# Four Pool instructions of two k chunks for the low part of each weight tile, in place of one of eight

## The chip, the cores and the metric

The kernel runs on one core of a Trainium2 chip. The metric is the device time of one execution in microseconds (us). The kernel before takes 2274.39 us, the median of three runs (2272.96 to 2277.73).

## The reference

The reference is one inference step of a decoder trunk with two layers. Each layer takes 528 prompt rows (16 meta tokens and 512 tokens) and 32 sample rows (8 sequences of 4) through the same weights:

```python
z = x @ w_in                       # q, k, v, indexer q/k/w, conv inputs, gates
attn = top-k attention             # prompt: keys chosen by an indexer
                                   # sample: the same over a paged cache of 2048 keys
cy = short convolution of cg * h
mix = (sigmoid(ga) * (attn @ w_oa) + sigmoid(gb) * ((bg * cy) @ w_ob)) @ w_o
x = layernorm(ALPHA * x + mix)
hdn = square(relu(x @ w_up))       # 1024 -> 4096
x = layernorm(ALPHA * x + hdn @ w_down)
```

All is fp32. What matters here is how the large products with weights are made.

## The kernel before

Each weight matrix is cut into tiles of 1024 rows by 128 columns, held in SBUF as 128 partitions x 8 k chunks x 128. There are 145 such tiles in a layer. fp32 accuracy comes from splitting each operand into a high part in the type fp32r and a low part, which is the rest: a product is WH·high + WL·high + WH·low, three matmuls per k chunk (`pair_products`, L659, for a tile over two halves of the rows, and `products`, L641, for one half).

A tile goes through four engines:

- SyncE loads it into the staging buffer ST0 or ST1, which alternate, as soon as the tile before in that buffer has its low part (`load`, L448, waits for `lo_done`).
- ScalarE casts it into WH (`high`, L1218), as soon as it is loaded and TensorE is through with the slot (`mm_done`), and counts `hi_done`.
- Pool (GpSimd) subtracts: WL = ST - WH (`rest`, L524), and counts `lo_done`.
- TensorE waits for `lo_done` of the tile, then makes all its matmuls (`unit`, L647; `half_unit`, L666).

Most stages alternate two slots for WH and WL. Where the rows are worked on in two halves (the start of a layer, the output projection, the first and the last group of the MLP), there are six slots, so tiles are made ahead.

The order of the work on each engine is written out by hand. On Pool it is a sequence of `rest` calls, with DMA issues of the paged attention between them: `gather(j)` (L570) issues four indirect DMAs that bring cache pages into KVB, after a wait until TensorE is through with the buffer.

VectorE's work between the products matters as well. A LayerNorm is made for two halves of the rows: the squares in SQ are summed (`ln_squares_sum`, L1801, lines L1805 and L1806, the last sum into SS), TensorE sums SS over the partitions for the variance (`half_var`, L688), and later X is scaled and split, with AXl as low part (`ln_scale`, L1813). In the MLP, MT holds relu of the up projection; VectorE squares it (L2245) and makes the low part AHl of the hidden rows (L2246), which the down projection waits for. After the attention, `split` casts MT into AHh (L1784) and makes AHl (L1785). BB is the gated convolution branch (L2142), and QIh the high part of the indexer's queries (L1861).

Of the kernel before, what the change touches and what calls it, by code (L numbers as in the profile page):

```python
# [12 lines left out]
F32 = mybir.dt.float32  # L13
# [5 lines left out]
ALU = mybir.AluOpType  # L19
# [5 lines left out]
KC = DM // P  # L25
# [206 lines left out]
def trunk_program(nc, a):  # L232
    with ExitStack() as ctx:

        def sb(name, shape, dt):
            return ctx.enter_context(nc.sbuf_tensor(name, shape, dt))
# [62 lines left out]
        ST = [sb(f"ST{s}", [P, KC, P], F32) for s in range(2)]  # L299
        WH = [sb(f"WH{s}", [P, KC, P], F32R) for s in range(2)]  # L300
        WL = [sb(f"WL{s}", [P, KC, P], F32R) for s in range(2)]
# [78 lines left out]
        def sem(name):  # L380
            return ctx.enter_context(nc.semaphore(name))
# [3 lines left out]
        lo_done = [sem(f"lo_done{s}") for s in range(2)]  # L385
# [137 lines left out]
        def _(pool):  # L523
            def rest(s, n, slot):  # L524
                pool.wait_ge(hi_done[s], n + 1)
                pool.tensor_tensor(WL[slot][:, :, :], ST[s][:, :, :], WH[slot][:, :, :].bitcast(F32),  # L526
                                   ALU.subtract).then_inc(lo_done[s], 1)

            def p1_rest(l, j):
                rest(j % 2, l * USES[j % 2] + j // 2, P1_SLOT[j])  # L530
# [5 lines left out]
            for l in range(DEPTH):  # L536
# [23 lines left out]
                with pool.Fori(0, 4 * (CONV + 1)) as i:  # L560
                    for s in range(2):
                        rest(s, l * USES[s] + i + phase_use(s, QH), s)
                with pool.Fori(0, 4) as i:
                    for s in range(2):
                        rest(s, l * USES[s] + i + phase_use(s, CONV), s)
# [1795 lines left out]
```

## Time and profile before

| | |
|---|---|
| median of three runs | 2274.39 us |
| the profiled execution's own time | 2281.04 us |
| its span | 2279.2 us |
| TensorE matmul busy | 2185.4 us (96%) |
| VectorE busy | 1253.8 us (55%) |
| ScalarE busy | 833.3 us (37%) |
| Pool busy | 849.2 us (37%) |
| Pool's subtractions for WL | 290, 705.7 us together |
| mean granted TensorE clock | 0.987 |

The span is from the first to the last instruction of the profiled execution. An engine's busy time is the time in which it ran an instruction, waits left out. The granted clock is a share of full speed.

### The profile page before, as it was taken

What the parts mean: (1) busy time and instruction counts of PE and PEld (TensorE: products, weight loads), DVE (VectorE), ACT (ScalarE), POOL (GpSimd) and SP (SyncE); (2) the same over time, 40 slices, a digit from 0 to 9 for tenths busy, and PEclk for the clock granted to TensorE, in tenths of its full rate; (3) what the DMA queues carried; (4) which work ended last, traced back from release to release, by engine and by line L of the source; (5) the groups of instructions that cost most, each with busy time, mean ns of one, the idle gap of its engine ahead of it and who ended that gap; (6) DMA issues with size and microseconds to landing.
All of it is one profiled execution on the core that took longest, in us unless ns stands there. A gap on an engine that the chain in (4) does not pass through costs nothing.

```text
span 2279.2 us, 44182 instructions
## 1 busy us (share of the span) xinstructions
PE 2185.4 (96%) x17087; PEld 2043.4 (90%) x17087; DVE 1253.8 (55%) x2163; ACT 833.3 (37%) x1503; POOL 849.2 (37%) x448
## 2 busy tenths in 40 slices
PE   7999999999899999999999999999998999999997
PEld 7989899977699999999999889999776989999996
DVE  2889566575466513222577985565835672223146
ACT  4244344434413513222343443444443253223133
POOL 4423222246434233433542222222564532434340
PEclk9999999999999999999999999999999999999998
DMA  4432222258723122223333222222685322232331
GB/s 142 143 86 72 56 66 59 63 176 273 245 83 103 57 80 86 83 83 87 116 108 96 81 77 56 66 56 66 224 295 176 101 85 65 83 92 83 90 104 40
DMA packets 331211, 239.48 MB, mean 105 GB/s; under 512 B 10648, under 2 KB 310920, under 8 KB 331064
## 3 DMA queue, kind: packets, MB, share of 16 engines
q1 hardware_dynamic: 303768, 152.85, 23.7%
q0 software_dynamic: 21248, 77.07, 9.7%
q10 hardware_dynamic: 6048, 7.48, 1.0%
q8 instruction: 106, 1.74, 0.3%
q14 instruction: 41, 0.34, 0.0%
HBM read 232.42 MB, written 4.96 MB: 104 GB/s over the span
## 4 chain that ended last, share of the span: by engine, by line
PE 83%; DVE 6%; DMA 3%; ACT 3%; issue 2%; POOL 2%; SPq 1%; ACTq 0%; DVEq 0%; POOLq 0%
PE PS L662 61%; PE PS L643 9%; PE PS L1025 2%; PE PB L932 2%; PE PB L905 2%; DMA KVB<-in_cache_k_dram,IDXH 2%; PE PB L1039 1%; POOL KVB L574 1%; PE PB L785 1%; DMA KVB<-in_cache_v_dram,IDXH 1%; PE PB L1089 1%; DVE SQ L1805 1%; PE PB L917 1%; DVE X L1798 1%; PE PB L820 1%
## 5 line engine op out<-in xcount | busy, mean ns | idle before, releaser
L526 POOL TENSOR_TENSOR WL<-ST,WH 128x1024 fp32r<-128x1024 f32 x290 | 705.7, 2435 | 1255.4 <-ACT WH L1221 1255.0
L1221 ACT CAST WH<-ST 128x1024 fp32r<-128x1024 f32 x290 | 303.4, 1048 | 795.1 <-PE PS L662 647.9
L662 PE MATMUL PS<-AXh,WH 128*128 128x280 f32 (+2 forms) x2656 | 576.9, 299 | 4.5 <-ACT GE L1553 4.5
L662 PE MATMUL PS<-AXl,WH 128*128 128x280 f32 (+2 forms) x2656 | 555.9, 291 | 0.0
L662 PE MATMUL PS<-AXh,WL 128*128 128x280 f32 (+2 forms) x2656 | 554.7, 290 | 0.0
L662 PEld LDWEIGHTS PS<-AXh,WH 128*128 128x128 f32 x2656 | 417.5, 189 | 15.6 <-issue 13.5
L662 PEld LDWEIGHTS PS<-AXl,WH 128*128 128x128 f32 x2656 | 422.2, 189 | 0.0
L662 PEld LDWEIGHTS PS<-AXh,WL 128*128 128x128 f32 x2656 | 420.5, 189 | 0.0
L662 PE MATMUL PS<-AHh,WH 128*128 128x280 f32 (+1 forms) x1152 | 243.8, 293 | 3.5 <-DVE AHl L2246 3.5
L662 PE MATMUL PS<-AHl,WH 128*128 128x280 f32 (+1 forms) x1152 | 240.9, 290 | 0.0
L662 PE MATMUL PS<-AHh,WL 128*128 128x280 f32 (+1 forms) x1152 | 240.2, 290 | 0.0
L2245 DVE TENSOR_TENSOR MT<-MT 128x560 f32<-128x560 f32 (+3 forms) x76 | 99.3, 1307 | 232.4 <-ACT AHh L1688 211.9
L662 PEld LDWEIGHTS PS<-AHh,WH 128*128 128x128 f32 x1152 | 181.7, 189 | 4.5 <-DVE AHl L2246 4.0
L662 PEld LDWEIGHTS PS<-AHl,WH 128*128 128x128 f32 x1152 | 183.1, 189 | 0.0
L662 PEld LDWEIGHTS PS<-AHh,WL 128*128 128x128 f32 x1152 | 182.0, 189 | 0.0
L2205 DVE TENSOR_TENSOR X<-X,PS 128x560 f32 (+5 forms) x60 | 36.8, 614 | 190.6 <-PE PS L662 165.7
L643 PE MATMUL PS<-AXh,WH 128*128 128x280 f32 (+1 forms) x416 | 126.0, 303 | 11.4 <-DVEq L1750 5.0
L643 PE MATMUL PS<-AXl,WH 128*128 128x280 f32 (+1 forms) x416 | 122.0, 293 | 0.0
L643 PE MATMUL PS<-AXh,WL 128*128 128x280 f32 (+1 forms) x416 | 121.9, 293 | 0.0
L643 PE MATMUL PS<-AHh,WH 128*128 128x280 f32 (+1 forms) x384 | 114.1, 297 | 3.8 <-issue 3.8
L643 PE MATMUL PS<-AHl,WH 128*128 128x280 f32 (+1 forms) x384 | 111.9, 291 | 0.0
L643 PE MATMUL PS<-AHh,WL 128*128 128x280 f32 (+1 forms) x384 | 111.7, 291 | 0.0
(296 smaller groups left out, 3161.5 us busy)
## 6 DMA issues: line engine op xcount, KB each, us to landing
ST<-in_w_in_dram SPq DMA_DIRECT2D x114, 512.0 KB, 3.8
ST<-in_w_up_dram SPq DMA_DIRECT2D x64, 512.0 KB, 4.0
ST<-in_w_down_dram SPq DMA_DIRECT2D x64, 512.0 KB, 3.5
ST<-in_w_conv_out_dram SPq DMA_DIRECT2D x16, 512.0 KB, 3.6
ST<-in_w_attn_out_dram SPq DMA_DIRECT2D x16, 512.0 KB, 4.4
ST<-in_w_o_dram SPq DMA_DIRECT2D x16, 512.0 KB, 3.6
XIN<-in_x_prompt_dram ACTq DMA_DIRECT2D x4, 512.0 KB, 7.7
o_y_dram<-NAT ACTq DMA_DIRECT2D x3, 512.0 KB, 2.7
```

The lines of the kernel that those rows point to most:

```text
L526: pool.tensor_tensor(WL[slot][:, :, :], ST[s][:, :, :], WH[slot][:, :, :].bitcast(F32), ALU.subtract).then_inc(lo_done[s], 1)
L574: pool.indirect_dma_start(KVB[j % 2][b4][:].rearrange("p t d -> p (t d)"), None, rows, bass.IndirectOffsetOnAxis(ap=IDXH[:, c, 4 * g + b4: ...
L643: mm = pe.matmul(out, x[:, k, :], y[:, k, r0:r1], start=(k == 0 and y is hi and x is WH[slot]), stop=(k == KC - 1 and y is lo))
L662: mm = pe.matmul(out[:, h, 0:w], x[:, k, :], y[:, k, r0 + w * h:r0 + w * h + w], start=(k == 0 and y is hi and x is WH[slot]), stop=(k == ...
L785: mm = pe.matmul(PB[0:n, sc_bank(2 * p + odd) + k0 // 512, 0:k1 - k0], x[hp, c0:c0 + n], y[hp, k0:k1], start=(i == 0), stop=(i == 2))
L820: tr = pe.transpose(PB[:, t % 2, P * i:P * i + P], IKB[g][:, j, tok:tok + 2, :].rearrange("p t d -> p (t d)"), ident[:, :])
L905: mm = pe.matmul(bank, q, KT[:, n, k0:k1], start=False, stop=True)
L932: mm = pe.matmul(PB[:, 3, 0:m], VN[0:k1, kt, HD * n:HD * n + HD], PPT[j % 2][0:k1, m * kt:m * kt + m], start=(kt == 0), stop=(kt == keys(r ...
L1025: tr = pe.transpose(bank[:, P * j:P * j + P], KVB[c % 2][b4][:, j, HD * n:HD * n + HD], ident[:, :])
L1221: act.copy(WH[slot][:, :, :], ST[s][:, :, :]).then_inc(hi_done[s], 1)
L2205: return dve.tensor_tensor(x, x, z, ALU.add)
L2245: own.link(dve.tensor_tensor(h, h, h, ALU.mult))
```

## The change

In `rest`, the one subtraction over all eight k chunks becomes four subtractions over two k chunks each. The first carries the wait for `hi_done`, the last counts `lo_done`.

```diff
             def rest(s, n, slot):
                 pool.wait_ge(hi_done[s], n + 1)
-                pool.tensor_tensor(WL[slot][:, :, :], ST[s][:, :, :], WH[slot][:, :, :].bitcast(F32),
-                                   ALU.subtract).then_inc(lo_done[s], 1)
+                for k in range(0, KC, 2):
+                    e = pool.tensor_tensor(WL[slot][:, k:k + 2, :], ST[s][:, k:k + 2, :], WH[slot][:, k:k + 2, :].bitcast(F32),
+                                           ALU.subtract)
+                e.then_inc(lo_done[s], 1)
```

The lines behind it move down by two: the subtraction is L527 after, the gathers are L576 in place of L574. The instructions of TensorE, VectorE, ScalarE and SyncE stay the same and in the same order.

Pool in the paged attention, from the end of one gather of cached values to the first subtraction of the attention output, before (KVB_53 to KVB_60 are the page buffers, WL the low part in slot 0 or 1):

```order
L574 DMA KVB_56<-in_cache_v_dram,IDXH 128x1024
L526 TENSOR_TENSOR WL<-ST,WH 128x1024 [waits hi_done0]
L574 DMA KVB_57<-in_cache_v_dram,IDXH 128x1024 [waits pv_mm]
L574 DMA KVB_58<-in_cache_v_dram,IDXH 128x1024
L574 DMA KVB_59<-in_cache_v_dram,IDXH 128x1024
L574 DMA KVB_60<-in_cache_v_dram,IDXH 128x1024
L526 TENSOR_TENSOR WL<-ST,WH 128x1024 [waits hi_done1]
```

The same place after the change:

```order
L576 DMA KVB_56<-in_cache_v_dram,IDXH 128x1024
L527 TENSOR_TENSOR WL<-ST,WH 128x256 [waits hi_done0]
L527 TENSOR_TENSOR WL<-ST,WH 128x256 x3
L576 DMA KVB_57<-in_cache_v_dram,IDXH 128x1024 [waits pv_mm]
L576 DMA KVB_58<-in_cache_v_dram,IDXH 128x1024
L576 DMA KVB_59<-in_cache_v_dram,IDXH 128x1024
L576 DMA KVB_60<-in_cache_v_dram,IDXH 128x1024
L527 TENSOR_TENSOR WL<-ST,WH 128x256 [waits hi_done1]
L527 TENSOR_TENSOR WL<-ST,WH 128x256 x3
```

No gather has moved against a tile; three instructions without a wait stand behind the first of each tile.

Pool at the tiles of the output projection with six slots, before (WL_126 to WL_132 are slots 2 to 5):

```order
L526 TENSOR_TENSOR WL<-ST,WH 128x1024 [waits hi_done0]
L526 TENSOR_TENSOR WL<-ST,WH 128x1024 [waits hi_done1]
L526 TENSOR_TENSOR WL_126<-ST,WH_125 128x1024 [waits hi_done0]
L526 TENSOR_TENSOR WL_128<-ST,WH_127 128x1024 [waits hi_done1]
L526 TENSOR_TENSOR WL_130<-ST,WH_129 128x1024 [waits hi_done0]
```

And after:

```order
L527 TENSOR_TENSOR WL<-ST,WH 128x256 [waits hi_done0]
L527 TENSOR_TENSOR WL<-ST,WH 128x256 x3
L527 TENSOR_TENSOR WL<-ST,WH 128x256 [waits hi_done1]
L527 TENSOR_TENSOR WL<-ST,WH 128x256 x3
L527 TENSOR_TENSOR WL_126<-ST,WH_125 128x256 [waits hi_done0]
L527 TENSOR_TENSOR WL_126<-ST,WH_125 128x256 x3
L527 TENSOR_TENSOR WL_128<-ST,WH_127 128x256 [waits hi_done1]
L527 TENSOR_TENSOR WL_128<-ST,WH_127 128x256 x3
L527 TENSOR_TENSOR WL_130<-ST,WH_129 128x256 [waits hi_done0]
L527 TENSOR_TENSOR WL_130<-ST,WH_129 128x256 x3
```

The tiles stand in the same sequence, each as four instructions.

## Rows read from the trace of the kernel before

**Rows 1.** The page's engines: busy us, share of the span, instructions.

```profile
PE 2185.4 (96%) x17087; PEld 2043.4 (90%) x17087; DVE 1253.8 (55%) x2163; ACT 833.3 (37%) x1503; POOL 849.2 (37%) x448
```

**Rows 2.** The page's groups: line, engine, op, count | busy, mean ns | idle before.

```profile
L526 POOL TENSOR_TENSOR WL<-ST,WH 128x1024 fp32r<-128x1024 f32 x290 | 705.7, 2435 | 1255.4 <-ACT WH L1221 1255.0
```

**Rows 3.** The waits, TensorE on VectorE: us in total, times, longest us.

```profile
PE PB L691 <- DVE SS L1806: 10.7, 6, 4.5
...
PE PS L643 <- DVE AXl L1822: 4.2, 5, 1.6
...
PE PS L662 <- DVE AHl L2246: 3.5, 2, 1.8
```

**Rows 4.** The timeline in the MLP, Pool and ScalarE: start us, us, what, idle before.

```profile
868.01 2.41 POOL L526 TENSOR_TENSOR WL<-ST,WH 128x1024 fp32r<-128x1024 f32 x1 [3.83 <-ACT WH L1221]
873.00 1.05 ACT L1221 CAST WH<-ST 128x1024 fp32r<-128x1024 f32 x1 [3.73 <-PE PS L662]
```

**Rows 5.** The timeline of Pool at the start.

```profile
0.32 0.11 POOL L2349 MEMSET const-bfloat16-1.0<- 128x1 bf16 x1
0.35 0.12 POOL L2349 MEMSET const-uint8-127<- 128x1 uint8 x1
24.01 4.75 POOL L526 TENSOR_TENSOR WL<-ST,WH 128x1024 fp32r<-128x1024 f32 x2 [6.18 <-ACT WH L1221]
```

**Rows 6.** The timeline of VectorE and Pool at queued subtractions.

```profile
564.94 0.93 POOL L574 DMA_INDIRECT KVB<-in_cache_k_dram,IDXH  x1 [0.30 <-issue]
565.89 2.38 POOL L526 TENSOR_TENSOR WL<-ST,WH 128x1024 fp32r<-128x1024 f32 x1
565.29 3.60 DVE L2142 TENSOR_TENSOR BB<-BB,GE 128x560 f32<-128x560 f32 x1
520.38 0.74 DVE L2142 TENSOR_TENSOR BB<-BB,GE 128x560 f32<-128x560 f32 x1
69.07 4.74 POOL L526 TENSOR_TENSOR WL<-ST,WH 128x1024 fp32r<-128x1024 f32 x2
68.77 5.28 DVE L1861 CAST QIh<-QI 128x400 fp32r<-128x400 f32 x1
```

**Rows 7.** The chain that ended last, in order of time: start us, us, what.

```profile
28.78 3.84 DMA ST<-in_w_in_dram
...
615.94 2.35 POOL WL L526
```

**Rows 8.** The timeline of Pool in the paged attention.

```profile
558.67 2.37 POOL L526 TENSOR_TENSOR WL<-ST,WH 128x1024 fp32r<-128x1024 f32 x1
561.20 0.95 POOL L574 DMA_INDIRECT KVB<-in_cache_k_dram,IDXH  x1 [0.16 <-PE PB L1089]
```

**Rows 9.** The timeline in a LayerNorm, and SS in the last one.

```profile
727.16 2.35 POOL L526 TENSOR_TENSOR WL<-ST,WH 128x1024 fp32r<-128x1024 f32 x1 [0.50 <-ACT WH L1221]
727.29 2.53 DVE L1806 TENSOR_TENSOR SS<-SQ 128x280 f32<-128x280 f32 x1
2245.57 0.44 DVE L1806 TENSOR_TENSOR SS<-SQ 128x272 f32<-128x272 f32 x1
```

**Rows 10.** The timeline at the end of the attention output.

```profile
684.99 2.43 DVE L1784 CAST AHh<-MT 128x560 f32 x1
687.54 0.74 DVE L1785 TENSOR_TENSOR AHl<-MT,AHh 128x560 f32 x1
688.35 0.52 PE L662 MATMUL PS<-AHh,WH 128*128 128x280 f32 x2
```

**Rows 11.** The timeline at the last group of the MLP.

```profile
1090.37 5.23 POOL L526 TENSOR_TENSOR WL<-ST,WH 128x1024 fp32r<-128x1024 f32 x2 [3.83 <-ACT WH L1221]
1091.54 1.04 ACT L1221 CAST WH<-ST 128x1024 fp32r<-128x1024 f32 x1
1091.67 1.71 DVE L2245 TENSOR_TENSOR MT<-MT 128x560 f32<-128x560 f32 x1 [3.64 <-ACT AHh L1688]
1093.55 2.65 DVE L2246 TENSOR_TENSOR AHl<-MT,AHh 128x560 f32 x1 [0.17 <-DVE MT L2245]
```

## The prediction

> **What bounds the kernel now.** I read the shares of the engines first: TensorE is busy for 2185.4 us, 96% of the span [rows 1]. So only what lengthens or shortens TensorE's waits can move the time, and they come to 2279.2 - 2185.4 = 94 us. Next I read the changed line's own group: 290 subtractions of 2435 ns, in front of which Pool idles 1255 us for ScalarE's cast of the tile [rows 2]. The reader is to see there that Pool has room. The subtraction reads two tensors in SBUF, so the third view is the waits, and in it TensorE's waits on VectorE: 10.7 us on SS, 4.2 on AXl, 3.5 on AHl [rows 3]. Of the 10.7 the longest single one, 4.5, falls in the last LayerNorm, when Pool has nothing left to do; the other 6.2 together with 4.2 and 3.5 are 13.9 us in stretches where Pool subtracts. Last comes the steady state in the MLP: Pool subtracts a tile from 868.01 to 870.42, and the next unit's cast, which starts as soon as TensorE has finished that unit, is at 873.00 [rows 4]. TensorE needs the tile only then, so a tile is ready 2.5 us early. In most of the 290 places a longer subtraction is therefore free, up to that much.
>
> **What the change does, and its price.** Removed: one Pool instruction of 128x1024 per tile. Added: four of 128x256 with the same elements, so three more instructions for each tile; only the first waits, only the last counts up the semaphore, so nobody may start on the tile earlier. The orders of the other engines do not move. Call d the time by which the tile's subtraction gets longer. No row shows a short subtraction. It can't be below nothing: the elements are the same and three starts are added. From below: tiny Pool instructions start 0.03 us apart [rows 5], so d is at least 3 x 0.03 = 0.1 us. From above: between the end of one of Pool's DMA issues and the start of the next stand 0.30 us [rows 6], so 3 x 0.30 = 0.9. I take the whole duration of a one-element Pool instruction, 0.12 [rows 5], that is d = 3 x 0.12 = 0.36: two long subtractions back to back took 4.75, hardly less than twice the 2.41 of one alone [rows 4, 5], so the fixed part isn't overlapped away.
>
> The Trainium skill (GPSIMD Engine Reference, the section Elementwise — side-by-side cycle accounting) gives 4497 ns for such an operation over 2048 elements. An estimate from it and from this trace's 2.4 us for 1024 leaves some 0.3 us of fixed cost in each instruction, d = 0.9; by that the sum below would be 22.6 in place of 9.6 us. No run here shows it yet.
>
> **Does VectorE get in between the four?** This decides the sign. A VectorE operation with two SBUF inputs, or a cast, is held up by a subtraction in progress: SS takes 0.44 us with Pool at rest and 2.53 beside it [rows 9]. With one long instruction the hold is up to 2.4 us. With four, it would be one piece, some 0.7 us, if VectorE came to its turn at a boundary. The rows speak against that. At 565.29 VectorE starts an addition of two SBUF tensors; Pool is still issuing the DMA of 564.94 then, and the subtraction queued behind that issue starts only at 565.89. The addition still lasts 3.60 us, to 568.89, past the subtraction's end at 568.27. At 520.38, with no subtraction queued, it took 0.74 [rows 6]. And the cast at 68.77 lasted 5.28 us, across two queued subtractions (69.07 to 73.81): it was through 0.24 us after the second and did not get the boundary between them [rows 6]. So a Pool instruction that stands ready behind another one keeps VectorE out. Pieces two to four stand ready by construction. I take it that four pieces hold VectorE as long as one did, and d longer.
>
> **The sum,** against the profiled execution's own 2281.04 us (span 2279.2); the median of the runs is 2274.39, 0.3% lower, and I add the difference to that.
> - Start: the third and fourth tile's subtractions run back to back [rows 5], and the DMA at 28.78, which waits for the second, is on the chain of waits [rows 7]. 2d.
> - Paged attention: Pool issues the gathers in program order with the subtractions between them. The one at 615.94 is on the chain, ahead of a gather [rows 7]. The one at 558.67 ends 0.16 us ahead of the next gather, which TensorE releases at the same moment [rows 8], so a longer one is in its way. 2 per layer, 4d.
> - End of the attention output: the cast of the last column, at 684.99, is held by a tile's subtraction to 687.42, and TensorE takes that column at 688.35, 0.07 after its low part is done [rows 10]. 1 per layer, 2d.
> - LayerNorm. In the first half at 723 the sums in SQ wait behind one subtraction, and SS, which starts at 727.29, behind the next at 727.16 [rows 9]. ScalarE's cast ahead of that one follows a DMA into the buffer that an earlier subtraction frees, so it moves as well and SS still loses. 2d for a half, three LayerNorms of two halves; the fourth has no subtraction left. 12d. Nothing hides this: TensorE waits for each half's variance at once.
> - The last group of the MLP, per layer: MT's square at 1091.67 now starts between two subtractions (1090.37, 5.23 together), and AHl at 1093.55 waits behind the second [rows 11]. With the first d longer, the second is ready before the first ends and goes ahead. Then the square follows both, and AHl's end comes 2d + 0.5 us later. Twice: 4d + 1.0.
> - All other places, the steady state above all: hidden by the 2.5 us. A down projection's first unit needs the last AHl; I count nothing there, which at d above 0.3 is a few tenths too little.
>
> Sum 24d + 1.0 = 24 x 0.36 + 1.0 = 9.6 us: **2274.4 + 9.6 = 2284.0 us**. At d = 0.2 it is 5.8, at 0.6 it is 15.4. These give the likeliest case its own range, 2279 to 2290.
>
> **Rivals.**
> 1. VectorE gets in between the pieces. Against it rows 6; for it that the addition there met a DMA issue first, and that MT's square did get the gap in rows 11, though there the second tile's cast ended only at 1092.58, about the moment of the boundary. Then a held operation waits at most one piece, (2.4 + 0.36) / 4 = 0.7 in place of 2.4 us, and some 70% of the 13.9 us go: 9.7 gained. Start, gathers and the output's cast still cost 8d = 2.9. Net -6.8: 2267.6. It decides as soon as SS beside a subtraction falls under 1.2 us. What comes next as a limit there is ScalarE's square ahead of SQ. The Trainium skill (SBUF — State Buffer, the section Who interferes with whom) says that whoever comes first gets the shared ports for the whole instruction and the other blocks until it ends, which, with four short instructions, leads to this rival; the cast over two instructions in rows 6 doesn't agree.
> 2. The pieces overlap as the tiny instructions do, d = 0.1, and VectorE stays out. For it the 0.03 us; against it the pair's 4.75. 24 x 0.1 + 1.0 = 3.4: 2277.8, not to be told from no change.
> 3. The fixed cost is at its upper bound, d = 0.9: 22.6 and the transitions of the MLP, where six times some 0.5 us appear: 2274.4 + 25.6 = 2300. For it only the DMA issues' distance, and those do other work.
>
> **How the numbers follow.** Forecast 0.54, rival 1 0.18, rival 2 0.18, rival 3 0.10. Range: down to 2269, which leaves out the better part of rival 1 (0.08), up to 2293, which leaves out rival 3 and a little of the forecast's tail (0.11). A measurement of this kernel tells about 0.2%, 4.5 us, from no change. Faster by more: rival 1 but for its weak end, 0.15. Within: rival 2, that weak end, and the forecast with d under 0.15, 0.22. Slower: the rest, 0.63.
>
> **What would show it.** The group of line 527 has 1160 instructions; four of them give the length of a tile, and 2.4 + d. If d is right, a tile's four span 2.7 to 2.8 us where nothing disturbs them. If VectorE is kept out, QIh's cast beside the two queued tiles lasts 5.6 us or more, SS in the first LayerNorm 2.5 or more, and TensorE's waits on SS grow from 10.7 to some 15 us. If it gets in, SS falls to about 1 us, the cast to 1, and the waits on SS, AXl and AHl fall under 10 us together; then the sign of my forecast is wrong. If TensorE waits for the subtraction itself in the steady state, the 2.5 us of cover was not there.

## The result and the profile after

The changed kernel takes 2272.95 us (median of 20 runs, 2265.56 to 2281.55) beside 2278.34 us for the kernel before (20 runs on the same chips, 2272.96 to 2284.63). The ratio is 0.9978, with a 95% interval of 0.9968 to 0.9988: the change makes the kernel faster by some 5 us. I had forecast 2284.0 us, 9.6 us more than the 2274.4 us that I worked from.

The profiled execution of after took 2281.55 us, the longest of its 20, so the spans of the two profiles are alike (2279.5 and 2279.2 us) and only places can be compared between them, not the totals. Its mean granted clock was 0.983, before's 0.987. From the page of after, the engines and the changed group:

```profile
PE 2189.2 (96%) x17087; PEld 2049.4 (90%) x17087; DVE 1127.5 (49%) x2163; ACT 835.4 (37%) x1503; POOL 1071.1 (47%) x1318
...
L527 POOL TENSOR_TENSOR WL<-ST,WH 128x256 fp32r<-128x256 f32 x1160 | 926.4, 831 | 1047.5 <-ACT WH L1223 1047.1
```

Pool is busy for 222 us more than before [rows 1, 2], VectorE for 126 us less, with the same 2163 instructions. VectorE's operations got shorter, so it does get in between the pieces. The timeline of after at the places of [rows 4, 6, 9]:

```profile
727.92 0.87 DVE L1808 TENSOR_TENSOR SS<-SQ 128x280 f32<-128x280 f32 x1
...
863.82 3.84 POOL L527 TENSOR_TENSOR WL<-ST,WH 128x256 fp32r<-128x256 f32 x4 [2.27 <-ACT WH L1223]
...
73.38 6.20 DVE L1863 CAST QIh<-QI 128x400 fp32r<-128x400 f32 x1
...
73.76 5.59 POOL L527 TENSOR_TENSOR WL<-ST,WH 128x256 fp32r<-128x256 f32 x8
```

SS beside a subtraction fell from 2.53 to 0.87 us. A tile in the MLP's steady state spans 3.84 us in place of 2.41, since VectorE's square and AHl now run in its gaps. But QIh's cast still waited out all eight pieces of two tiles, as in [rows 6]. So both things that the prediction set against each other happen in one trace. These eight pieces, with VectorE kept out, take 5.59 us, 2.80 a tile in place of 2.40: d, the time by which a tile's subtraction gets longer, is 0.40.

TensorE's waits in after, to be read against [rows 3]:

```profile
PE PS L645 <- DVE AXl L1824: 7.9, 8, 1.1
PE PB L693 <- DVE SS L1808: 7.8, 4, 4.5
...
PE PS L645 <- POOL WL L527: 4.9, 3, 2.7
```

The wait for AHl (3.5 us) is gone and SS is 2.9 us less, but AXl is 3.7 us more. A wait for the subtraction itself is new. These rows don't add up to 5 us.

### The profile page after: what moved, and what is told of

Its sections match the earlier page's. It is cut to its first block, busy times and chain, and to the rows that moved or that the text cites. A ratio compares the mean times of both kernels' runs of the same rounds, so it can differ in the third digit from the quotient of the medians.

```text
span 2279.5 us, 45052 instructions
## 1 busy us (share of the span) xinstructions
PE 2189.2 (96%) x17087; PEld 2049.4 (90%) x17087; DVE 1127.5 (49%) x2163; ACT 835.4 (37%) x1503; POOL 1071.1 (47%) x1318
## 4 chain that ended last, share of the span: by engine, by line
PE 82%; DMA 4%; POOL 4%; ACT 4%; DVE 3%; issue 2%; ACTq 0%; POOLq 0%; SPq 0%; DVEq 0%
PE PS L664 60%; PE PS L645 7%; POOL WL L527 3%; PE PS L1027 2%; PE PB L934 2%; PE PB L907 2%; PE PB L1041 1%; DMA KVB<-in_cache_k_dram,IDXH 1%; POOL KVB L576 1%; PE PB L1091 1%; PE PB L787 1%; ACT WH L1223 1%; PE PB L919 1%; DVE X L1800 1%; DMA ST<-in_w_down_dram 1%
## 5 line engine op out<-in xcount | busy, mean ns | idle before, releaser
L527 POOL TENSOR_TENSOR WL<-ST,WH 128x256 fp32r<-128x256 f32 x1160 | 926.4, 831 | 1047.5 <-ACT WH L1223 1047.1
L2247 DVE TENSOR_TENSOR MT<-MT 128x560 f32<-128x560 f32 (+3 forms) x76 | 50.1, 659 | 259.1 <-ACT AHh L1690 239.9
L645 PE MATMUL PS<-AXh,WH 128*128 128x280 f32 (+1 forms) x416 | 128.5, 309 | 14.9 <-DVE AXl L1824 7.9
```

The costliest lines, as they stand in the source:

```text
L527: e = pool.tensor_tensor(WL[slot][:, k:k + 2, :], ST[s][:, k:k + 2, :], WH[slot][:, k:k + 2, :].bitcast(F32), ALU.subtract)
L645: mm = pe.matmul(out, x[:, k, :], y[:, k, r0:r1], start=(k == 0 and y is hi and x is WH[slot]), stop=(k == KC - 1 and y is lo))
L2247: own.link(dve.tensor_tensor(h, h, h, ALU.mult))
```

## The experiments

All kernels below have this function in place of before's, with `parts` 1 where nothing else is said; the first edit of each is the number of pieces by place. Ratios are to runs of the kernel before on the same chip, with 95% intervals; gap_by_wait alone is a single execution.

```diff
-            def rest(s, n, slot):
+            def rest(s, n, slot, parts=1):
                 pool.wait_ge(hi_done[s], n + 1)
-                pool.tensor_tensor(WL[slot][:, :, :], ST[s][:, :, :], WH[slot][:, :, :].bitcast(F32),
-                                   ALU.subtract).then_inc(lo_done[s], 1)
+                m = KC // parts
+                for k in range(0, KC, m):
+                    e = pool.tensor_tensor(WL[slot][:, k:k + m, :], ST[s][:, k:k + m, :], WH[slot][:, k:k + m, :].bitcast(F32),
+                                           ALU.subtract)
+                e.then_inc(lo_done[s], 1)
```

### Where the gain is: half-row stages against the rest

Theory A put it where [rows 3] had pointed, in the LayerNorms and the last group. Three kernels split the 290 tiles between them, and one had two pieces everywhere.

```diff
 # halves_four: four pieces in the half-row stages
-                rest(j % 2, l * USES[j % 2] + j // 2, P1_SLOT[j])
+                rest(j % 2, l * USES[j % 2] + j // 2, P1_SLOT[j], 4 if l else 1)
-                column_rests(MLP + 2 * NG - 1, (0, 1, 2, 3, 4, 5, 0, 1))
+                column_rests(MLP + 2 * NG - 1, (0, 1, 2, 3, 4, 5, 0, 1), 8 * (4,))
 # (WO and the first group of the MLP likewise; column_rests hands parts on, which is left out here)
 # others_four: parts=4, and 1 in these places
 # halves_four_last_two: as halves_four, but in the last group
+                column_rests(MLP + 2 * NG - 1, (0, 1, 2, 3, 4, 5, 0, 1), 2 * (4,) + 6 * (1,))
 # two_pieces: parts=2 everywhere
```

halves_four. 

> Four pieces only for the tiles that Pool makes while the rows are worked on in halves (output projection, first and last group of the MLP, start of the second layer: 57 of the 290 tiles); one instruction for the other 233. Theory A (the gain is VectorE's two-input operations getting in between the pieces while TensorE waits for them in a LayerNorm and in the last group; the four pieces' extra 0.4 us costs at the start and at the gathers): the whole gain stays and the cost at the start and the gathers goes, 8 us faster than before, ratio 0.9965 (0.995 to 0.998), so about 3 us faster than the change; TensorE still waits over 2 us for the last tile of the last group in each layer. Theory B (the gain lies in the other stages, where VectorE's busy time fell most): ratio 1.000 (0.9985 to 1.0015).

others_four. 

> The complement: one instruction for the 57 tiles of the half-row stages, four for the other 233. Theory A: only the costs are left, 2d = 0.8 us at the start, 4d = 1.6 us at the gathers and a few tenths at the output's end, with d = 0.4: 3 us slower, ratio 1.0013 (1.000 to 1.003); TensorE's waits on SS and AHl are those of before, 10.7 and 3.5 us. Theory B: 5 us faster, ratio 0.998 (0.9965 to 0.999).

halves_four_last_two. 

> As the first run, but of the last group's eight tiles in a layer only the first two are in four pieces, the other six are one instruction (45 of the 290 tiles in four pieces). Theory A: the low part AHl of the hidden rows still gets in between the pieces, and the tiles behind it are made as fast as before, so TensorE no longer waits for the last tile (2.7 and 2.1 us in the change's trace): 12 us faster than before, ratio 0.995 (0.9935 to 0.9965). If the last tile is late for another reason than the longer subtraction (the load into ST), the wait stays and the ratio is that of the first run. Theory B: ratio 1.000.

two_pieces. 

> Two instructions of four k chunks for every tile. A piece should take 1.3 us and the tile 2.53, d = 0.13. Theory A: a VectorE operation is held up to 1.3 us in place of 0.7, SS beside a subtraction takes some 1.3 us, and the costs at the start, the gathers and the last tiles shrink to a third: about the same time as the change, 4 to 8 us faster than before, ratio 0.9975 (0.996 to 0.999). If VectorE needed a gap that grows with the number of boundaries, a third of the gain is left: ratio 0.999 to 1.000.

Measured: halves_four 0.9996 (0.9986 to 1.0006), others_four 0.9974 (0.9963 to 0.9985), halves_four_last_two 0.9973 (0.9964 to 0.9981), two_pieces 0.9978 (0.9968 to 0.9988). Theory A fell on the first two: the half-row stages as a whole bring nothing, and the 233 other tiles, which were to cost 3 us, bring 6. The third shows why the first is at zero: with six tiles per layer made whole again, 5 to 6 us appear (0.9973 for 0.9996, medians 2272.88 and 2278.89 us), so a gain is given back there.

How it is given back stands in the timeline of Pool in the last group of layer 2. Before:

```profile
2202.02 5.22 POOL L526 TENSOR_TENSOR WL<-ST,WH 128x1024 fp32r<-128x1024 f32 x2 [3.65 <-ACT WH L1221]
...
2224.00 2.38 POOL L526 TENSOR_TENSOR WL<-ST,WH 128x1024 fp32r<-128x1024 f32 x1 [0.65 <-ACT WH L1221]
```

After, with the matmul that waits for the last tile:

```profile
2202.09 6.79 POOL L527 TENSOR_TENSOR WL<-ST,WH 128x256 fp32r<-128x256 f32 x8 [2.27 <-ACT WH L1223]
2211.36 6.07 POOL L527 TENSOR_TENSOR WL<-ST,WH 128x256 fp32r<-128x256 f32 x8 [2.49 <-ACT WH L1223]
2218.99 3.04 POOL L527 TENSOR_TENSOR WL<-ST,WH 128x256 fp32r<-128x256 f32 x4 [1.56 <-ACT WH L1223]
...
2228.20 2.98 POOL L527 TENSOR_TENSOR WL<-ST,WH 128x256 fp32r<-128x256 f32 x4 [2.67 <-ACT WH L1223]
...
2231.24 0.40 PE L645 MATMUL PS<-AHh,WH 128*128 128x272 f32 x1 [2.06 <-POOL WL L527]
```

Both pairs start at 2202.0, but the last tile ends at 2231.18 in place of 2226.38. Here tiles are made ahead in a ring of two staging buffers: the subtraction frees ST, then the next load, cast and subtraction follow. A subtraction that takes 3.0 us in place of 2.4 lengthens every round, and the first pair already takes 6.79 us in place of 5.22. TensorE, on half tiles, catches up with the last one. The waits for it in halves_four, and in all_but_last_six of the next set, which has whole tiles there (in halves_four_last_two, which differs from halves_four in these tiles alone, 0.6 us are left):

```profile
PE PS L646 <- POOL WL L528: 3.5, 2, 2.8
```

```profile
PE PS L646 <- POOL WL L528: 0.4, 1, 0.4
```

### The attention and the first two tiles

Compared by place, the traces with pieces in the attention have it shorter. There VectorE searches for the threshold of the top keys, bit by bit: it counts the keys below a candidate (JK), TensorE adds the counts over the partitions, and VectorE sets the next bit in bs, an operation of one element per partition with two SBUF inputs. Before and after, the operations on bs (count: shortest, median and longest in ns, first and last start in us), which start with a first one in each layer (L1965, later L1967) and end with a last one (L1983, L1985):

```profile
L1980 DVE SCALAR_TENSOR_TENSOR bs<-bs x60: 159/160/2257, 249.8 to 1552.1; 128x1 int32<-128x1 int32 x60
...
L1965 DVE TENSOR_SCALAR bs<-PB x2: 157/158/158, 240.1 to 1366.2; 128x1 f32<-128x1 f32 x2
...
L1983 DVE TENSOR_TENSOR bs<-bs x2: 159/160/160, 433.5 to 1557.4; 128x1 int32<-128x1 int32 x2
```

```profile
L1982 DVE SCALAR_TENSOR_TENSOR bs<-bs x60: 158/160/595, 250.3 to 1553.0; 128x1 int32<-128x1 int32 x60
...
L1967 DVE TENSOR_SCALAR bs<-PB x2: 157/157/157, 241.8 to 1369.3; 128x1 f32<-128x1 f32 x2
...
L1985 DVE TENSOR_TENSOR bs<-bs x2: 159/160/160, 431.7 to 1556.6; 128x1 int32<-128x1 int32 x2
```

A one-element operation of 0.16 us took up to 2.26 us beside a subtraction; it now takes at most 0.60 us. The search takes 433.5 - 240.1 = 193.4 us in layer 1 and 1557.4 - 1366.2 = 191.2 in layer 2 before, 189.9 and 187.3 after. Theory C: the gain is here and in the first two tiles of the last group.

```diff
 # attention_four: in the two loops of tiles ahead of the gathers
-                        rest(s, l * USES[s] + i + phase_use(s, QH), s)
+                        rest(s, l * USES[s] + i + phase_use(s, QH), s, 4)
-                        rest(s, l * USES[s] + i + phase_use(s, CONV), s)
+                        rest(s, l * USES[s] + i + phase_use(s, CONV), s, 4)
 # last_two_four: only
+                column_rests(MLP + 2 * NG - 1, (0, 1, 2, 3, 4, 5, 0, 1), 2 * (4,) + 6 * (1,))
 # attention_and_last_two: both
 # all_but_last_six: parts=4, and the last six tiles of that line 1
```

attention_four. 

> Four pieces only in the two loops of tiles that run beside the prompt's attention and its search for the top keys (96 of the 290 tiles), one instruction elsewhere. Theory C (after the first runs: the 6 us of the 233 tiles come from the attention, where VectorE's chain of one-element operations on the threshold bs and its passes JK and PP are each held by a subtraction while TensorE waits for their result; matmuls between 234 and 490 us are 2.2 to 4.4 us earlier in the traces with pieces there): 7 us faster, ratio 0.997 (0.9955 to 0.9985), and the waits of TensorE on JK go from 0.8 and 1.0 us in a layer to nothing. Rival D (the gain comes from the steady state of the MLP, the attention output or the gathers): ratio 1.000 (0.999 to 1.001).

last_two_four. 

> Four pieces for only the first two tiles of the last group of the MLP in each layer, four tiles in all. Theory C: TensorE's two waits for AHl (1.70 and 1.82 us) go, nothing else changes: 4 us faster, ratio 0.9983 (0.9975 to 0.999). Rival E (the gain of the kernel with 45 tiles in pieces was in its LayerNorms): 0 to 1 us, ratio 0.9998.

attention_and_last_two. 

> The two runs before together, 100 tiles in pieces. Theory C: the two gains add up, 11 us faster, ratio 0.9952 (0.994 to 0.9968). Rivals D and E: 1.000.

all_but_last_six. 

> The change, but the last six tiles of the last group in each layer are one instruction each (12 of 290 tiles). Theory C: TensorE's waits for the last tile (2.7 and 2.1 us, and 2 us that the tile is later than it would have to be) go, all else is as in the change: 5 us faster than the change, 10 to 11 us faster than before, ratio 0.9953 (0.994 to 0.9965). If it is as fast as the kernel with 100 tiles in pieces, the extra length at the start, the gathers and the LayerNorms costs nothing that can be measured; if it is slower by 3 us or more, that is its price. Rival F (the last tile is late because of a slow load): as the change, ratio 0.9978.

Measured: attention_four 0.9970 (0.9958 to 0.9982), last_two_four 0.9977 (0.9968 to 0.9987), attention_and_last_two 0.9940 (0.9925 to 0.9956), all_but_last_six 0.9954 (0.9939 to 0.9969). Beside 2278.4 us these are 6.6, 5.2, 13.9 and 11.0 us by the medians. Rivals D, E and F are out. The two gains add up within the noise (11.8 us by their sum, 10 to 17 by the interval of the kernel with both), four tiles alone are worth 5 us, and the late last tile costs the change about as much. TensorE's waits of before that concern them:

```profile
PE PB L942 <- ACT Q L1518: 5.0, 2, 2.5
...
PE PB L942 <- DVE JK L1955: 1.8, 4, 0.6
```

In attention_four the wait for JK is gone, that for Q is less, and AHl's is still there:

```profile
PE PS L665 <- DVE AHl L2249: 3.5, 2, 1.8
...
PE PB L945 <- ACT Q L1521: 3.5, 2, 1.7
```

In last_two_four it is the reverse: no wait for AHl is listed, and these two are as before:

```profile
PE PB L945 <- ACT Q L1521: 5.0, 2, 2.5
...
PE PB L945 <- DVE JK L1958: 1.8, 4, 0.6
```

The search itself, from its first to its last operation on bs, in attention_four and then in last_two_four, whose tiles there are whole:

```profile
L1968 DVE TENSOR_SCALAR bs<-PB x2: 157/158/159, 239.3 to 1362.1; 128x1 f32<-128x1 f32 x2
...
L1986 DVE TENSOR_TENSOR bs<-bs x2: 160/160/160, 429.1 to 1549.4; 128x1 int32<-128x1 int32 x2
```

```profile
L1968 DVE TENSOR_SCALAR bs<-PB x2: 158/158/159, 239.3 to 1362.4; 128x1 f32<-128x1 f32 x2
...
L1986 DVE TENSOR_TENSOR bs<-bs x2: 159/160/160, 431.4 to 1552.2; 128x1 int32<-128x1 int32 x2
```

That is 189.8 and 187.3 us with pieces, 192.1 and 189.8 without. The profiled execution of before, with 193.4 and 191.2, was some 1.3 us longer in each layer than this, with the same whole tiles. So, by these single executions, the search accounts for some 4.8 of attention_four's 6.6 us; where the rest lies beside the 96 tiles, no run separates.

Whether the pieces cost anything at the start, the gathers and the LayerNorms can't be told: all_but_last_six is 3 us behind the kernel with 100 tiles in pieces, but the intervals overlap.

### How fine the pieces

```diff
 # hundred_tiles_two, hundred_tiles_eight: the same 100 tiles with parts 2 and 8
 # hundred_tiles_thin: the same 100 tiles, one instruction over 8 of 128 columns (the low part of the other 120 is left out)
+                n = P if parts == 1 else 8
+                e = pool.tensor_tensor(WL[slot][:, :, 0:n], ST[s][:, :, 0:n], WH[slot][:, :, 0:n].bitcast(F32), ALU.subtract)
```

hundred_tiles_two. 

> The same 100 tiles (96 beside the prompt's attention, the first two of the last group in each layer), in two pieces of four k chunks. Theory C (a VectorE operation that arrives while a piece runs is held to the end of that piece): held up to 1.3 us in place of 0.7, so the last group gives back half of its 4 us and the attention a part: 8 us faster than before, ratio 0.9964 (0.995 to 0.998). If the number of boundaries does not matter: as with four, 0.994.

hundred_tiles_eight. 

> The same 100 tiles in eight pieces of one k chunk. A piece should take 0.42 us and the tile 3.3, d = 0.9. Theory C: held up to 0.4 us; what is left to gain in the attention is small and the longer tile stays within the 2.5 us of cover: ratio 0.9935 (0.992 to 0.9955). If the cover is used up, TensorE waits for the subtraction itself in the attention and the ratio goes back to 0.996 or more.

hundred_tiles_thin. 

> In the 100 tiles one subtraction over only 8 of the 128 columns (the rest of the low part is left out), some 0.25 us in place of 2.4, so VectorE is hardly held there: the bound of what pieces can bring in these places. Theory C: 15 us faster, ratio 0.9935 (0.9915 to 0.995), hardly more than four pieces bring. If pieces leave much of the hold in place: 0.990 or less.

Measured: two pieces 0.9983 (0.9971 to 0.9995), less than expected though within its range; eight 0.9935 (0.9921 to 0.9950); thin 0.9918 (0.9904 to 0.9932), beside 0.9940 with four. The longest duration of the one-element operation on bs shows how the hold changes, with two and with eight pieces:

```profile
L1983 DVE SCALAR_TENSOR_TENSOR bs<-bs x60: 158/159/1145, 247.5 to 1545.5; 128x1 int32<-128x1 int32 x60
```

```profile
L1983 DVE SCALAR_TENSOR_TENSOR bs<-bs x60: 158/159/470, 244.1 to 1541.0; 128x1 int32<-128x1 int32 x60
```

It falls with the piece: 2.26, 1.15, 0.60, 0.47 us for one, two, four and eight. The search follows less than that: 189.4 and 187.0 us with two pieces, as short as with four, and 188.1 and 185.6 with eight. What two pieces visibly lack is the last group, where TensorE waits for AHl as long as before (3.5 us):

```profile
PE PS L665 <- DVE AHl L2249: 3.8, 2, 2.0
```

That group was worth 5.2 us with four pieces; between two pieces and four lie some 10 us by the ratios, and where the other half goes these traces don't show.

Four recover some 14 of the 19 us that the thin subtraction shows as the bound. It is an upper bound, since a short subtraction also frees the staging buffer earlier. Eight can't be told from four, and the longer tile stays hidden in the attention. Both beat before and the change.

### What keeps QIh's cast out

In [rows 6] and in after, an operation waited for a whole queue of subtractions. In each case it was in progress when a subtraction started right behind an indirect DMA's issue. Theory G takes the issue for the cause, rival H the queue.

```diff
 # on attention_and_last_two; settle() between an issue of indirect DMAs and the next subtraction
 # gap_after_issue:
+            def settle():
+                pool.drain()
+                for _ in range(16):
+                    pool.sem_inc(started, 1)
 # gap_counts: without the drain, 12 counts
 # gap_by_wait: no settle(); ahead of the first loop of tiles
+                pool.wait_ge(third_split, l + 1)   # VectorE counts it up with the third part of QIl
```

gap_after_issue. 

> The kernel with 100 tiles in four pieces; between an issue of indirect DMAs and a subtraction that follows it, Pool drains and counts a semaphore that nobody waits for up 16 times, so the subtraction no longer starts right behind the issue. Theory G (in ten traces a VectorE operation in progress when a subtraction starts right behind a DMA issue was held through all the queued subtractions, 39 of 41 times, but never when Pool had been idle before): QIh's cast takes 0.4 to 1.2 us in place of 6.1, no operation is held over more than one piece. Rival H (it is the cast that is kept out, or the queue of ready pieces, whatever stands ahead of them): QIh's cast still takes over 5 us wherever it meets the queue. In time: 0.994 (0.9925 to 0.9955) by both, since TensorE does not wait for that cast.

gap_counts. 

> As the run with the drain, but Pool only counts the semaphore up 12 times between the issue of the indirect DMAs and the next subtraction; the drain, behind which Pool stood idle for over 8 us, is gone. Theory G (only a subtraction that starts right behind the issue keeps out the operation in progress): QIh's casts take 0.4 us, or at most one piece more, in place of 6.1, and no operation in progress at the start of a subtraction is held; ratio 0.994 (0.992 to 0.996), as without the gap. Rival H (the queue of ready pieces keeps it out, whatever stands ahead of it): an operation in progress when the queue starts is still held through all of it, 5 us or more for QIh's cast.

gap_by_wait. 

> The kernel with 100 tiles in four pieces; Pool waits, between the issue of the indexer's DMAs and the subtractions behind them, until VectorE has made the third of its four parts of QIl. So the queue of pieces starts while the fourth cast of QIh is in progress, but Pool has stood idle before. Theory G (the issue directly ahead is what keeps VectorE out): that cast takes 0.4 us, or one piece more, and the operations behind it get in at the next piece. Rival H (a queue of ready pieces keeps out what is in progress when it starts): that cast takes 3 to 6 us, as in the other kernels.

gap_after_issue took 1.0305 (1.0288 to 1.0322): behind the issues Pool stood idle for 8.35 us before the first piece, and none met the cast, so it decides nothing between G and H. The time that I had expected was wrong: VectorE's operations around the gathers (483 to 671 and 1597 to 1788 us in before) fall behind by some 36 us in each layer.

```profile
77.69 6.32 POOL L528 TENSOR_TENSOR WL<-ST,WH 128x256 fp32r<-128x256 f32 x8 [8.35 <-issue]
```

gap_counts took 0.9952 (0.9936 to 0.9969), but the counts made no gap: the pieces start 0.03 us behind the last issue, and the cast is kept out of all eight. VectorE and Pool there:

```profile
68.99 6.12 DVE L1872 CAST QIh<-QI 128x400 fp32r<-128x400 f32 x1
...
68.33 0.94 POOL L564 DMA_INDIRECT IKB<-in_cache_idx_k_dram,IDX  x1 [0.30 <-issue]
69.30 5.58 POOL L528 TENSOR_TENSOR WL<-ST,WH 128x256 fp32r<-128x256 f32 x8
```

gap_by_wait (2264.91 us, before 2279.35, one run each) has the same queue, but Pool idle ahead of it:

```profile
71.78 0.36 DVE L1866 CAST QIh<-QI 128x400 fp32r<-128x400 f32 x1
72.18 1.12 DVE L1867 TENSOR_TENSOR QIl<-QI,QIh 128x400 fp32r<-128x400 f32 x1
...
68.35 0.94 POOL L561 DMA_INDIRECT IKB<-in_cache_idx_k_dram,IDX  x1 [0.30 <-issue]
72.12 7.95 POOL L529 TENSOR_TENSOR WL<-ST,WH 128x256 fp32r<-128x256 f32 x8 [2.84 <-DVE QIl L1867]
```

The cast in progress at 72.12 takes its 0.36 us, and the operation behind it gets in after the first piece; it is the same in layer 2. But the cast had only 0.02 us to go when the queue started (0.04 in layer 2), so this run alone doesn't settle it. The trace of after does more. There 27 VectorE operations with two SBUF inputs were in progress when the four pieces of a tile started behind an idle Pool, 26 of them with over 0.1 us to go, and none took over 0.01 us more than the fastest of its kind. And the casts of the attention output, beside pieces with no issue ahead, take 0.78 us, where one took 2.43 before [rows 10]:

```profile
687.37 0.78 DVE L1786 CAST AHh<-MT 128x560 f32 x1
```

So rival H doesn't hold: a queue of ready pieces lets VectorE in, unless it starts right behind an issue. In all sixteen traces, of the casts and two-input operations on SBUF that were in progress when a subtraction started, 58 of 65 took over 0.3 us longer where it started right behind an issue, and none of 550 where Pool had been idle, though only the two of gap_by_wait among these are casts. That is how the cases fall; by what mechanism is not shown. Among the seven is an exception that stays open: in hundred_tiles_eight the cast met the queue right behind an issue in both layers and took 0.62 us.

## Why the prediction was wrong

- **What bounds the kernel.** That only TensorE's waits can move the time held. The choice of them was too narrow: I took SS, AXl and AHl [rows 3] as all that the contention costs. The search's waits (JK, Q) lie in the same view and don't name a subtraction; the stretch they lie in gave 6.6 us, some 4.8 of them in the search. A wait for ScalarE's Q or PP is one for VectorE's chain ahead of it.
- **d.** Taken as 0.36, measured 0.40, so this term was sized about right. The 4497 ns of the Trainium skill (GPSIMD Engine Reference, Elementwise — side-by-side cycle accounting) had led to an estimate of 0.9; the trace doesn't bear that out, and rival 3 falls with it.
- **"Does VectorE get in between the four?"** This is the step that failed: "four pieces hold VectorE as long as one did". The runs showed the opposite: VectorE gets in after one piece, SS takes 0.87 us in place of 2.53, and what I had as a loss of 9.6 us is a gain of some 5. I had generalised from two cases in [rows 6] that both stood right behind a DMA issue. Before's own trace had the other case: MT's square in [rows 11] got the boundary between two queued subtractions, and I explained it away with the cast's end. Counted in before's timeline (VectorE's copies, casts and elementwise operations that had started ahead of a subtraction and alone would have ended after its start), 5 of 6 were held behind an issue and none of some 80 behind an idle Pool. The rule of the Trainium skill that I weighed there (SBUF — State Buffer, Who interferes with whom) agrees with the operations that arrive inside a subtraction, SS above all. It doesn't agree with the cast of gap_counts, which came ahead of the subtractions, though during the issue, and was yet kept out for 6.12 us.
- **Start, 2d, and paged attention, 4d.** 2.2 us by the sum; not to be told from nothing in the runs: others_four carries these costs and attention_four doesn't, and they measure 0.9974 and 0.9970.
- **End of the attention output, 2d.** Opposite in sign at its place: the cast that was held for 2.43 us [rows 10] takes 0.78 after. No wait of TensorE over 0.3 us belongs to it in either trace, so what it is worth in time isn't shown.
- **LayerNorm, 12d.** Not there, and neither is rival 1's gain. SS and AXl together are 14.9 us before and 15.7 after: the wait moved from the one to the other. It moves without pieces, too: others_four, with whole tiles in the LayerNorms, has 7.8 and 6.6 us. So the shift need not come from the pieces; no run separates its cause.
- **Last group, 4d + 1.0.** Opposite in sign: AHl's 3.5 us go, and last_two_four measures 5.2 us. What I didn't see is the other half of the group, the ring of staging buffers, where the longer tiles make the last one late (waits of 2.7 and 2.1 us); it costs as much again. The 2.5 us of cover, read in the steady state, hold there, and in the search as well, but not in this stage.
- **Rival 1** had the mechanism and nearly the number, 2267.6 against 2274.4 (0.9970, within the measured interval), from parts that didn't hold: it took the gain from SS, AXl and AHl. By the runs it is 6.6 from the attention and 5.2 from the last group, less about 5.5 for the last tile (0.9978 against 0.9954), together 6.3 us, beside 5 measured. That its number came so near is luck. I gave it 0.18, a mistake that follows from the step that failed.

## What to carry to other kernels

Where a long Pool instruction with two SBUF inputs runs beside a serial chain of short VectorE operations that TensorE waits for, cut it into shorter pieces, at those places only. Here four of 0.7 us took 0.9940 of the time, two of 1.3 us only 0.9983, and eight were no better than four. Leave it whole where TensorE waits for the tile itself at the end of a ring of buffers: 100 of 290 tiles in pieces took 0.9940, all of them 0.9978. Before a hold seen in two rows is taken for a rule, count all operations of the trace that met the same situation, and list what stood ahead of each.

## What the runs showed of the hardware

- A VectorE operation with two SBUF inputs, or a cast, that arrives inside a Pool subtraction waits for that instruction's end, not for those queued behind it: SS took 2.53 us beside one instruction and 0.87 beside four. Of 343 copies, casts and operations on two tensors that arrived inside a piece with another ready behind it in after, 8 missed the boundary and waited for the next piece as well, having arrived in the piece's last 0.04 us.
- One in progress when a subtraction starts behind an idle Pool isn't held: none of 550 in the sixteen traces, 548 of them two-input operations.
- One in progress when a subtraction starts within some 0.03 us of the end of an indirect DMA's issue is held in most cases (58 of 65), as a rule until the queue is through: 6.12 us for eight pieces of 0.7. In attention_four one got in after four of the eight (3.35 us). During the issue itself it isn't held: in after a cast of 0.36 us ran wholly beside one, and in gap_after_issue, where no subtraction follows the issue, QIh's cast at its end took 0.46 us. It is not only casts: the product of two SBUF tensors in BB, which the prediction calls an addition, lasted 3.67 us in two_pieces, across both pieces.
- VectorE holds Pool too: a piece of 0.74 us takes up to 1.82 in after, and the four of a tile 3.84 in the steady state.
- A drain behind indirect DMA issues kept Pool idle for 8.35 us; twelve counts of a semaphore in its place made no gap (0.03 us).
